# The end of a mixture of experts: last weight transfers split by depth, first scatter moved between depths, constant products left out, three stores

### Which function is being tuned?

```python
def run_block(args):
    tok, e = args
    xb = xf[tok]
    hid = jax.nn.silu(xb @ w_gate[e]) * (xb @ w_up[e])
    return hid @ w_down[e]
...
y = jnp.zeros((n_tok, d), f32).at[buf_t].add(
    outs.reshape(cap, d).astype(f32) * buf_w[:, None])
...
x = x + gt2 * hierarchical_moe(h2, w_coarse[l], b_coarse[l], w_fine[l], b_fine[l],
                               w_gate[l], w_up[l], w_down[l])
return rms_norm_2(x, g_final)
```

### What does the change do?

The last four blocks (both halves of the down projection of experts 30 and 31) come in two transfers of 512 KB each: for either half depths 0 and 1 of both experts, then depths 2 and 3 of both. The last down projection takes each half in two parts, with a wait for each. The scatter of the first half stands between depths 1 and 2 of the second half. VectorE's first four additions and ScalarE's first three squares move ahead of their work on the second half, and TensorE's first three sums ahead of the second scatter. The table for the root is loaded earlier by a root of one column. The three constant products are gone; their semaphore `s_done` too. The result is stored in chunks 0 to 3, 4 to 6, and 7.

```diff
@@ -118,6 +118,7 @@
 STREAM += MOE
 PLACE = {t: n for n, t in enumerate(STREAM)}
 NBLK = len(STREAM)
+LAST = MOE[-4:]
 
 
 
@@ -329,6 +330,7 @@
 
 
         s_ring = [sem(f"ring{i}_landed") for i in range(RING2)]
+        s_upper = [sem(f"last{i}_upper_landed") for i in range(4)]
         s_cols, s_cons, s_x = sem("cols_landed"), sem("cons_landed"), sem("x_landed")
         s_dft, s_small, s_wa2, s_out = sem("dft_landed"), sem("small_landed"), sem("wa2_landed"), sem("out_stored")
         s_rope_in = sem("rope_landed")
@@ -505,7 +507,6 @@
         s_rv = signal("routing_dve", [[(name, 0), (name, 1)] for name in ("m1", "asg", "d")] + [("rkm",), ("flag",), [("comb", 0), ("comb", 1)]])
         s_rank = signal("ranks", [("rank",)])
         s_rel = signal("experts_used", MOE)
-        s_done = signal("experts_done", [(0,), (1,)])
         s_fin = signal("final_added", [(c,) for c in range(KC)])
 
 
@@ -706,16 +707,23 @@
                 elif n >= RING:
                     used(STREAM[n - RING])
                 w = width(tag)
-                e.dma_start(block_of(tag)[:, 0:w], wblk[n, :, 0:w]).then_inc(landed(tag)[0], 16)
+                if tag not in LAST:
+                    e.dma_start(block_of(tag)[:, 0:w], wblk[n, :, 0:w]).then_inc(landed(tag)[0], 16)
+                elif LAST.index(tag) % 2:
+                    for depth in range(2):
+                        r = slice(depth * BW // 2, (depth + 1) * BW // 2)
+                        for i in (LAST.index(tag) - 1, LAST.index(tag)):
+                            x = LAST[i]
+                            e.dma_start(block_of(x)[:, r], wblk[PLACE[x], :, r]).then_inc(landed(x)[0] if depth else s_upper[i], 16)
                 if n == 17:
                     e.dma_start(xT[:, :, :], xin_d).then_inc(s_x, 16)
                 if n == 30:
                     e.dma_start(small[:, 0:NSM], small_d).then_inc(s_small, 16)
                     e.dma_start(wa2[:, :], wa2_d).then_inc(s_wa2, 16)
-            for c in (0, 4):
-                e.wait_ge(*s_ny.at(6, c + 3, 0))
-                e.dma_start(out_d[:, c:c + 4, :], hM[:, c:c + 4, :]).then_inc(s_out, 16)
-            e.wait_ge(s_out, 32)
+            for a, b in ((0, 4), (4, 7), (7, 8)):
+                e.wait_ge(*s_ny.at(6, b - 1, 0))
+                e.dma_start(out_d[:, a:b, :], hM[:, a:b, :]).then_inc(s_out, 16)
+            e.wait_ge(s_out, 48)
 
 
 
@@ -1375,12 +1383,15 @@
             t.then_inc(*r_gxp.up(q, j))
 
         def pe_routed(e):
-            def side_by_side(out, p, name, half, kcs, lhs, start, stop):
+            def side_by_side(out, p, name, half, kcs, lhs, start, stop, depths=range(4)):
                 tags = [(name, 2 * p + i, half) for i in range(2)]
                 ws = [expert_block(tag) for tag in tags]
-                e.wait_ge(*landed(tags[0]))
-                e.wait_ge(*landed(tags[1]))
-                for kk in range(4):
+                for i in range(2):
+                    if tags[i] in LAST and depths[0] == 0:
+                        e.wait_ge(s_upper[LAST.index(tags[i])], 16)
+                    else:
+                        e.wait_ge(*landed(tags[i]))
+                for kk in depths:
                     for i in range(2):
                         t = e.matmul(out[64 * i:64 * i + 64, :], lhs(kcs + kk, i), ws[i][:, kk, :], start=start and kk == 0, stop=stop and kk == 3)
                         if kk == 3:
@@ -1426,7 +1437,13 @@
                 for half in range(2):
                     if p:
                         e.wait_ge(*r_ol.at(p - 1, half))
-                    side_by_side(bank[6 + half], p, "ed", half, 0, lhs, True, True)
+                    if p == NP - 1:
+                        side_by_side(bank[6 + half], p, "ed", half, 0, lhs, True, True, range(2))
+                        if half:
+                            scatter(p, 0)
+                        side_by_side(bank[6 + half], p, "ed", half, 0, lhs, True, True, range(2, 4))
+                    else:
+                        side_by_side(bank[6 + half], p, "ed", half, 0, lhs, True, True)
 
 
             def scatter(p, half):
@@ -1437,14 +1454,15 @@
                         t = e.matmul(acc(c), osp[:, part_, c * P:(c + 1) * P], Sw[:, p % 2, :], start=p == 0 and part_ == 0 and c % 2 == 0,
                                      stop=p == NP - 1 and part_ == 1, skip_group_check=True)
                 t.then_inc(*r_sc.up(p, half))
-                if p == NP - 1:
-                    e.wait_ge(*r_sc.at(p, half)).then_inc(*s_done.up(half))
 
             for p in range(NP + 2):
                 q = p // 2
                 if p < NP:
                     gate_up(p)
-                if p >= 2:
+                if p > NP:
+                    pe_sums(e, 6, range(3))
+                    scatter(NP - 1, 1)
+                elif p >= 2:
                     for half in range(2):
                         scatter(p - 2, half)
                 if p < NP:
@@ -1455,11 +1473,10 @@
                 if q < 7:
                     gather(e, q + 1, 2 * (p % 2) + 1)
                     gather(e, q + 1, 2 * (p % 2))
-            constants_only(e, 3, 5)
-            pe_sums(e, 6)
+            pe_sums(e, 6, range(3, KC))
 
         def pe_dense(e):
-            s_rel.count = s_done.count = 0
+            s_rel.count = 0
             e.wait_ge(*r_gxa.at(0, 3))
             e.wait_ge(*r_gxv.at(0, 2))
             e.wait_ge(*d_dg.at("dg"))
@@ -1507,6 +1524,8 @@
                         tag = ("ed", x, half)
                         w = expert_block(tag)
                         e.wait_ge(*landed(tag))
+                        if tag in LAST:
+                            e.wait_ge(s_upper[LAST.index(tag)], 16)
                         for q in range(4):
                             for k in range(4):
                                 if q == 0 and half == 0:
@@ -1521,7 +1540,6 @@
                     up(p)
                 if p >= 1:
                     down(p - 1)
-            e.wait_ge(*s_rel.end()).then_inc(s_done.sem, 2)
 
 
 
@@ -1920,18 +1938,19 @@
             act_gathered(e, 0, 3)
             e.wait_ge(*s_rv.at("flag"))
             over = e.value_load(flag[0:1, 0:1], min_val=0, max_val=1)
-            def last_norm():
-                squares(6, lambda c: e.wait_ge(*s_fin.at(c)), range(KC))
+            def last_squares(cs):
+                squares(6, lambda c: e.wait_ge(*s_fin.at(c)), cs)
+
+            with e.If(over == 0):
+                act_routed(e, last_squares)
+                last_squares(range(3, KC))
                 root(6)
-
-            with e.If(over == 0):
-                act_routed(e)
-                last_norm()
             with e.Else():
                 s_sqa.count -= KC
                 s_root.count -= 1
                 act_dense(e)
-                last_norm()
+                last_squares(range(KC))
+                root(6)
 
         def act_gathered(e, q, j):
             e.wait_ge(*r_gxp.at(q, j))
@@ -1939,7 +1958,7 @@
                 t = e.activation(dst, src, ACT.Identity, bias=shift)
             t.then_inc(*r_gxa.up(q, j))
 
-        def act_routed(e):
+        def act_routed(e, last_squares):
             for p in range(NP + 1):
                 q = p // 2
                 if p < NP:
@@ -1951,9 +1970,13 @@
                     if p >= 2:
                         e.wait_ge(*s_rel.at("ed", 2 * p - 3, 1))
                     e.activation(hidT[:, p % 2, :, :], bank[4][:, :].rearrange("p (k n) -> p k n", k=4), ACT.Copy).then_inc(*r_hidT.up(p))
+                    if p == NP - 1:
+                        e.activation(tiny[:, 204:205], eps, ACT.Sqrt)
                 if 1 <= p <= NP:
                     e.wait_ge(*r_gs.at(p - 1))
                     for half in range(2):
+                        if p == NP and half:
+                            last_squares(range(3))
                         e.wait_ge(*s_rel.at("ed", 2 * p - 1, half))
                         if p >= 2:
                             e.wait_ge(*r_sc.at(p - 2, half))
@@ -2671,25 +2694,21 @@
             e.tensor_tensor(grouped(comb), in_group(100), by_group(44), ALU.mult).then_inc(*s_rv.up("comb", 0))
             e.wait_ge(*s_rv.at("comb", 1))
             over = e.value_load(flag[0:1, 0:1], min_val=0, max_val=1)
-            def last_norm():
-                for c in range(KC):
-                    if c % 4 == 0:
-                        e.wait_ge(*s_done.at(c // 4))
-                    added_last(c)
-                normed(6)
-
             def added_last(c):
                 e.scalar_tensor_tensor(xT[:, c, 0:L], acc(c), modcol(2, 0, 5, c), xT[:, c, 0:L], ALU.mult, ALU.add).then_inc(*s_fin.up(c))
 
             with e.If(over == 0):
-                dve_routed(e)
-                last_norm()
+                dve_routed(e, added_last)
+                normed(6)
             with e.Else():
                 s_fin.count -= KC
                 s_ny.count -= KC
                 own_v.count -= 1
                 dve_dense(e)
```

(14 more changed lines are left out.)

### What did one profiled run look like?

One profiled execution on the slowest core, in us unless ns is written; L12 is line 12 of the kernel. 1 busy time (PEld: TensorE's weight loads), 2 busy tenths in 40 slices (PEclk: granted clock), 3 DMA queues, 4 the chain that ended last, 5 costly groups with the idle time before them and its releaser, 6 DMA issues.

```text
span 1545.3 us, 21214 instructions
## 1 busy us (share of the span) xinstructions
PE 1468.3 (95%) x8642; PEld 1061.8 (69%) x8642; DVE 750.9 (49%) x1384; ACT 519.1 (34%) x1037; POOL 79.1 (5%) x78
## 2 busy tenths in 40 slices
PE   5999999999999999989999999999999998889987
PEld 3666878878787798877999997898344443334333
DVE  0436766667654886665545676585222212111103
ACT  2324222222344444454444567753111111101102
POOL 0201000000200241001000000010000000000000
PEclk9999999999999999999999999999999999999999
DMA  8693554554423343103765456538999999999994
GB/s 355 270 376 129 213 188 153 209 191 164 147 96 125 137 187 142 55 30 111 288 244 177 159 179 242 221 130 349 390 426 426 427 426 426 427 426 426 426 427 190
DMA packets 54566, 390.50 MB, mean 253 GB/s; under 512 B 6064, under 2 KB 6208, under 8 KB 8000
## 3 DMA queue, kind: packets, MB, share of 16 engines
q1 hardware_dynamic: 53888, 387.72, 63.1%
q10 hardware_dynamic: 576, 1.36, 0.2%
HBM read 388.01 MB, written 1.05 MB: 252 GB/s over the span
## 4 chain that ended last, share of the span: by engine, by line
PE 74%; DMA 20%; DVE 3%; ACT 2%; issue 1%; SPq 0%; DVEq 0%; ACTq 0%
PE twin L813 49%; DMA ring<-in_wblk 20%; PE twin L1385 9%; PE twin L753 3%; PE twin L1272 1%; PE twin L733 1%; PE twin L1090 1%; PE twin L1373 1%; PE twin L1026 1%; PE twin L824 1%; PE twin L724 1%; PE twin L1050 1%; PE twin L1437 1%; DVE wlo L2090 1%; DVE rst L2143 1%
## 5 line engine op out<-in xcount | busy, mean ns | idle before, releaser
L2090 DVE TENSOR_TENSOR wlo<-ring,whi 128x512 fp32r<-128x512 f32 (+1 forms) x396 | 260.1, 706 | 146.8 <-ACT whi L1542 144.0
L1542 ACT ACTIVATE whi<-ring 128x512 fp32r<-128x512 f32 (+1 forms) x408 | 225.1, 612 | 187.3 <-PE twin L813 125.1
L813 PE MATMUL twin<-Hh,whi 128*128 128x256 f32 (+1 forms) x848 | 280.8, 331 | 3.1 <-DVE Hl L2152 2.1
L813 PE MATMUL twin<-Hl,whi 128*128 128x256 f32 (+1 forms) x848 | 277.8, 328 | 0.0
L813 PE MATMUL twin<-Hh,wlo 128*128 128x256 f32 (+1 forms) x848 | 277.8, 328 | 0.0
L1385 PE MATMUL twin<-ring,xg 128*64 128x512 f32 x888 | 229.2, 596 | 25.5 <-DMA ring<-in_wblk 21.1
L813 PEld LDWEIGHTS twin<-Hh,whi 128*128 128x128 f32 x848 | 161.8, 191 | 27.8 <-issue 7.2
L1385 PEld LDWEIGHTS twin<-ring,xg 128*64 128x64 f32 x888 | 73.1, 137 | 152.8 <-issue 150.3
L813 PE MATMUL twin<-hsp,whi 128*128 128x512 f32 (+1 forms) x704 | 172.9, 338 | 0.9 <-DVE hsp L2237 0.9
L813 PEld LDWEIGHTS twin<-Hl,whi 128*128 128x128 f32 x848 | 161.9, 191 | 13.8 <-issue 0.2
L813 PEld LDWEIGHTS twin<-Hh,wlo 128*128 128x128 f32 x848 | 161.7, 191 | 13.7
(11 more groups left out here) (354 smaller groups left out, 2085.5 us busy)
## 6 DMA issues: line engine op xcount, KB each, us to landing
ring<-in_wblk SPq DMA_DIRECT2D x336, 1024.0 KB, 9.0
small<-in_wblk SPq DMA_DIRECT2D x13, 1024.0 KB, 26.0
tmp<-in_wblk SPq DMA_DIRECT2D x13, 1024.0 KB, 25.9
xnat<-in_xnat SPq DMA_DIRECT2D x4, 512.0 KB, 6.8
xT<-in_xin SPq DMA_DIRECT2D x1, 2048.0 KB, 11.5
ring<-in_wblk SPq DMA_DIRECT2D x4, 512.0 KB, 3.7
out<-hTm SPq DMA_DIRECT2D x2, 512.0 KB, 3.0
small<-in_small SPq DMA_DIRECT2D x1, 738.0 KB, 7.6
```

What stands on the lines that cost most here:

```text
L813: t = e.matmul(out, a, b, start=start and n == 0, stop=stop and n == 2)
L1542: e.activation(hi, w, ACT.Copy).then_inc(*s_hi.up(m, h))
L2090: e.tensor_tensor(lo, w, hi.bitcast(F32), ALU.subtract).then_inc(*s_lov.up(m, h))
```

### How fast was the old version?

| what | value |
|---|---|
| time, median of 3 | 1547.59 us |
| the three times | 1551.18, 1547.59, 1545.64 us |
| span of the profiled execution | 1545.3 us |
| TensorE busy, share of span | 1468.3 us, 95% |
| mean granted TensorE clock, 1500 to 1530 us and 1530 to 1540 us | 1.00 and 0.97 |
| DMA rate, 1500 to 1510 us | 428 GB/s |
| last weight block landed | 1523.22 us |

### Did it help?

New time over old: 0.9979, so close to no change.

| what | before | after |
|---|---|---|
| median | 1547.01 us (20 runs) | 1543.62 us (20 runs) |
| ratio, 95% interval | | 0.9979 (0.9971 to 0.9987) |
| span of the profiled execution | 1545.3 us | 1539.7 us |
| first product of the last down projection | 1519.36 us | 1516.71 us |
| start of the root | 1536.10 us | 1530.59 us |

The spans differ by 5.6 us, but 2.65 us of that are there before the changed stretch begins, as the row of the first product shows (1519.36 and 1516.71 us). Over the seven kernels here, with one profiled execution each, that product starts anywhere from 1515.78 to 1522.17 us. So the kernels are compared from the first product of the last down projection on.

A forecast was written before the change was run, and what follows sets the result against it. One chain, mostly computation from the last half's down products to the store, was taken as the bound. 3.3 us before the root plus 0.4 us at the last store made 3.7 us (0.24%): 1543.9 us, range 1541.0 to 1546.6.

The forecast's parts named there:

- two terms of the sum: Of the 3.7 us: 3.3 us up to the root's start, and 0.4 us at the last store's landing.
- That the sums would follow the squares: TensorE's tail before the root: sums follow squares one by one, last sum at 1532.8 us; part of the 3.3 us.
- one term of 3.3 us: New chain up to the root: last sum ends at 1532.8 us, the root had started at 1536.1, so 3.3 us go.
- the last step: End of the chain before the root: last square at 1532.4 us, last sum at 1532.8 us.
- All steps ahead of it: Last down products to last square: first scatter 1526.0 us, depths 2 and 3 1527.8, second scatter 1530.3, additions 1531.9, square 1532.4.
- The moved scatter and early sums: Last down projection: first scatter (1.16 us) where its operands are ready, three sums before the second; no separate gain stated.
- The splitting of the transfers: Last weight transfers: splitting gives at most the 0.34 us wait; lower parts are needed 2.8 us after the old landing.
- The three stores: End of the kernel: last store waits for one chunk instead of four; estimated 0.4 us, one scaling step, of 3.0 us landing.
- The fear that the clock would fall: TensorE without constants: about 6 us of products take twice as long, leaving 1550 us; slower by over 0.3% had chance 0.06.

### Why was the prediction right, and which terms were off?

The prediction was 1543.9 us and a change within 0.3%; measured were 1543.62 us and a ratio of 0.9979 (0.9971 to 0.9987). For the gain it had 3.7 us, 0.24%; the medians differ by 3.39 us, and the traces show 2.86 us up to the root and 0.08 us behind it, 2.94 us in all. That the time came within 0.3 us is in part luck: the interval of the ratio alone allows 2.0 to 4.5 us, and two terms of the sum were too large.

**The main cause** of the gain is that the three constant products are gone. They stood in TensorE's order between the last scatter and the sums of squares. With them the eight sums started together behind the constants, at 1532.6 us, when the first square had been ready since 1529.4 us. Leaving out these three products, and nothing else, shortened the stretch from the first product of the last down projection to the start of the root from 16.74 to 14.17 us, 2.57 us of the 2.86 us that the whole change gave; the kernel took 0.9983 of its time (0.9972 to 0.9994). Putting them back into the changed kernel lengthened that stretch from 13.88 to 15.60 us, and its time could no longer be told from the kernel before (0.9995, 0.9982 to 1.0008).

The parts, by that stretch:

| kernel | stretch, us |
|---|---|
| before | 16.74 |
| before, constants out | 14.17 |
| before, constants out, root's table early | 14.16 |
| before, constants out, last transfers split | 13.60 |
| whole change, but whole transfers | 14.43 |
| whole change | 13.88 |
| whole change, constants put back | 15.60 |

**That the sums would follow the squares** instead of standing behind the constants was right, and was put together with the moved scatter and sums into one term of 3.3 us; measured were 2.86 us. What made it too large is the last step. The prediction let the last sum end 0.4 us behind the last square, as if TensorE were waiting for each square. It ended 0.89 us behind: the last four sums take 2.01 us, 0.5 us each, and the squares come every 0.40 us, so once the first of the four is released at 1528.56 us the sums run behind. All steps ahead of it fell within 0.15 us of where they were put. Counted from the first product of the last down projection, the first scatter ended at 6.51 us (predicted 6.6), depths 2 and 3 at 8.38 (8.4), the second scatter at 10.84 (10.9), the additions at 12.52 (12.5), the last square at 12.97 (13.0).

**The moved scatter and early sums** were counted as part of the gain: of the 3.3 us, the constants' 2.81 us and the 0.34 us of wait leave some 0.15 us for them. As a part of their own they cost. With the constants out and the transfers split, the old order (scatters, additions, squares and sums as in the kernel before) took 13.60 us and the new one 13.88 us; with whole transfers it was 14.17 and 14.43 us. The reason lies in who is busy. From the first down product to the root TensorE works 13.12 of 13.58 us in the old order. Every product that is moved ahead pushes others back, so only idle time can be won. The old order has 0.30 us of wait for the second half's low part and 0.15 us for a square; in the new one the last four additions start only when the second scatter has ended (in the old order VectorE is still at the first four then), and TensorE waits 0.59 us for the first of the late squares. That is 0.14 us of the 0.28; nearly all the rest is 0.13 us more of busy time (13.25 against 13.12 us), with the products in more and shorter groups. The step that failed is thus the credit to the reordering, hidden in a sum that was nearly right.

**The splitting of the transfers** was put at no more than 0.34 us, the wait that the trace showed. It gave 0.55 us (14.43 against 13.88 us). A half's 16 products take 3.65 us, and both halves without a wait 7.09 us, so the second half's then start 3.44 us behind the first's, ahead of the end of the last of these; with the wait it was 3.98 us. The wait cost its idle time and the overlap that it broke.

**The early load of the root's table** was given no time. In the old order with the constants out it has none: with it 14.16 us, without it 14.17 us. There the load of 1.28 us runs beside the last sums and ended 0.08 us ahead of the last one, so it was hidden by little. In the changed kernel it wasn't taken out. There the last sum ends only 0.89 us behind the last square, so a load of 1.28 us begun behind that square would end some 0.4 us after the sums. By this estimate the early load keeps some 0.4 us off the new order, and the new order without it would cost some 0.7 us and not 0.28. The Trainium skill, ScalarE: Activation LUTs, section What ACT_TABLE_LOAD costs, gives about 1283 ns for the load and 1380 ns more for a drain. The traces agree with the first. They show no 1380 ns more: with the constants out and the transfers split, the load began 0.02 us behind the last square and the root 1.36 us after the load did (1530.60 and 1531.96 us), 0.02 us behind the last sum. The measurement decides.

**The three stores** were estimated at 0.4 us, the time of one scaling step, as the last store would wait for one chunk instead of four. But in either kernel it waits for the last chunk: it was issued 0.02 to 0.03 us behind the last scaling in both, so only a shorter landing could gain. From the first scaling to the end of the span the changed kernel took 6.82 us and the one before 6.90 us. Over all kernels here those with three stores took 6.82 to 6.91 us and those with two 6.86 to 7.09 us, with means 0.1 us apart. The last store took 3.1 us to land with 128 KB and 3.2 us with 512 KB, so a quarter of the bytes gained 0.1 us. Whether the store of 384 KB just ahead of it holds it up wasn't tried.

**The fear that the clock would fall** without the constants didn't come true. The granted clock was 1.00, TensorE's 2.4 GHz, in each stretch up to the root, with the sums at 0.46 us each where they ran in one group. In the changed kernel TensorE had been busy without a gap for the 10 us before. In the kernel before with the constants alone left out it had idled for 0.35 us and 0.30 us shortly before, and the clock was 1.00 there too.

What is open: why the reordered kernel's products take 0.13 us more busy time, which lies near what the modelled ends of products can tell; what the early load of the table is worth in the new order; and which of the moved pieces costs, as they were only moved together. The 2.65 us by which the profiled execution of the changed kernel was ahead at the first product of the last down projection are no effect of the change that a run here shows; the 2.94 us of the traces lie in the 2.0 to 4.5 us of the ratio's interval without it. In the three profiled executions with split transfers that product starts at 1515.78 to 1518.36 us and in the four with whole ones at 1518.85 to 1522.17 us. But two of the three ran 2.1 and 3.5 us below the median of their kernel, and one of the four 2.8 us above, so this shows no gain ahead of the stretch.

### What carries over to other kernels?

Products that only keep TensorE busy are free only while nothing waits behind them in its order: look at when the operands of the next real work are ready, and at the granted clock without them. Where one engine is busy through the tail, moving its work ahead wins only its idle time and can make new waits, so remove the waits that are there first. Judge each part of a bundled change by a stretch with fixed ends: here one of five parts gave 2.57 of 2.86 us, one cost 0.28 us, and that cost can't be seen in the total time.

### What did the runs show of the hardware?

A wait shown as 0.33 us between two groups of down products cost 0.54 us, since groups without a wait overlap (32 products 7.09 us, 16 products 3.65 us). A last store of 128 KB, issued behind one of 384 KB, landed after 3.1 us, and a last one of 512 KB, behind another of 512 KB, after 3.2 us. The load of the root's table took 1.28 us; it began 0.02 us behind the last square, and the root began 0.08 us behind its end. Without the constant products the sums ran at a granted clock of 1.00, behind waits of 0.30 and 0.35 us.
